# A delta-rule scan whose decay rows come by a repeating load, and a router whose transposes stand inside the next tile's products

## The chip, the cores and the metric

The kernel runs on one core of one Trainium2 chip. The metric is the device time of one execution in microseconds (us), the median over runs. The engines are TensorE (PE, with its weight loads as PEld), VectorE (DVE), ScalarE (ACT), GpSimd (POOL) and SyncE (SP). Each runs its own instruction list in order, and they wait for one another by semaphores. Transfers (DMA) are issued from the lists of SP and ACT.

## The reference

One layer of a hybrid backbone over 1024 latent tokens and 256 context tokens of width 1024. A normed and modulated input is projected and mixed by three branches: a gated delta rule that is scanned in both directions in chunks of 64 tokens, a windowed attention and a linear recurrence. The branches are gated, summed and projected, and added to the input. A second norm feeds a router of 16 experts, each of which takes its best 128 tokens.

```python
gb = jnp.cumsum(blocks(g), axis=-1)                       # decays inside a chunk
diff = gb[..., :, None] - gb[..., None, :]
decay = jnp.where(incl, jnp.exp(jnp.where(incl, diff, 0.0)), 0.0)
k_beta = kb * betab[..., None]
a_mat = jnp.where(strict, jnp.einsum('nbhid,nbhjd->nbhij', k_beta, kb) * decay, 0.0)
t_mat = unit_lower_inverse(a_mat)
qk = jnp.einsum('nbhid,nbhjd->nbhij', qb, kb) * decay
...
v_new = u_c - w_c @ s
o = (q_c * jnp.exp(g_c)[..., None]) @ s + qk_c @ v_new
s = s * jnp.exp(g_last)[..., None] + jnp.einsum(
    'bhcd,bhce->bhde', k_c * jnp.exp(g_last - g_c)[..., None], v_new)
...
x = x + mx[2] * ox
hx = modulate(rmsnorm(x, norm2_g[layer]), mx[3], mx[4])
aff = jax.nn.softmax((h @ w_router).astype(F32), axis=-1)
gates, idx = lax.top_k(jnp.swapaxes(aff, 1, 2), cap)
```

Everything is float32. A large product is made of three: both factors are split into a high part, which is a copy in a format that PE multiplies faster, and a low part, the rest, and the high by high, low by high and high by low products are summed.

## The kernel before

The program is a row of stages with a barrier of all engines behind each: `front`, `lru`, `swa`, `gdn_project`, `gdn_scan`, `gdn_finish`, `merge`, `project_out`, `experts`. Inside a stage each engine has a list that is written out by hand. Tokens lie in 10 tiles of 128, two of context (CT) and eight of latents (XT).

`gdn_project` makes q, k and v of the scan and stores them by tiles to DRAM (`gdn_tiles`). It also makes the decays `G.g` and their cumulative sums `G.gb`, 128 tokens by 80 columns: 10 tiles by 2 directions by 4 heads.

`gdn_scan` runs 10 steps. A step takes one tile forward (d = 0) and one backward (d = 1), each of two chunks and four heads. PE's list for a step is: `grams` for each direction, `fill`, `turn_A` for each direction, `fill`, six `power` rounds for the inverse, then the scan over two chunks, with a `fill` behind each part. A fill is a fixed piece of another work, the branch gates' projection (L279 to L281), which has no tie with the scan but its weights: SP loads them, ACT makes the high half (`gate_high`), POOL the low half (`gate_low`, tile `gate_w_low`), ACT copies the results (`copy_gates`) and SP stores them. Which job stands in which fill is a fixed division of 384 k-steps over 140 places.

`grams` first multiplies a matrix of ones with `rows_full`, which POOL makes per step and direction from the decays and a triangle (L1872). The result, in PSUM `bank(d, 1)`, holds every token's cumulative decay on all partitions. `make_diffs` (DVE, L1655 to L1661) subtracts the decay of each partition's token from it. `exps` (ACT, L1756 to L1763) takes exp of the differences twice (D and DT) and of the rows themselves (E). POOL multiplies D into the beta mask `gdns_bm` (L1882). `make_A` (DVE, L1668, L1671) multiplies it with the Grams into `gdns_P` (A) and DT with the q k products into `gdns_QKDT`; `turn_A` (PE, L1532, L1536) turns A, and `first_PT` (ACT, L1768) copies it. `load_tile` (ACT's queue, L1811) loads a tile of the step after next behind the exps.

`project_out` goes over the eight latent tiles. PE makes the products of tile t (L2214: 8 k-steps of three pairs), then routes tile t - 1: it turns h2 in eight transposes (L2186, tile `branch_swa`), turns the probabilities of tile t - 2 (L2202), waits for ACT's copy of h2T (L2228, `keep_turned`) and makes the logits (L2195). ACT's list for tile t is the copy of h2T, the high half of the next tile (L2240, `keep_high`), Square, Sqrt, and the Exp of the softmax of tile t - 1; Square needs no table of its own, Sqrt and Exp load theirs. DVE makes the low half (L2283, `keep_low`), x1 (L2299, L2300, tile `branch_gdn`), h2 (L2308, L2309) and the softmax's small steps (L2274 to L2279).

Of the kernel before, what the change touches and what calls it, by code (L numbers as in the profile page):

```python
# [1061 lines left out]
def gdn_project(core, G):  # L1062
# [12 lines left out]
        "sums_kept", "exps", "dve_steps"))  # L1075
    with ExitStack() as ctx:
# [17 lines left out]
        st = sb("gdn_stats", [P, 4, NT])  # L1094
        block = ctx.enter_context(nc.Block())
# [4 lines left out]
        by_channel = flat[:, 1536:3072]  # L1100
        ab = ps[:, 6, 0:NT * 16].rearrange("p (t c) -> p t c", c=16)
# [18 lines left out]
        def _(sp):  # L1120
# [29 lines left out]
            for b in range(2):  # L1150
                sp.wait_ge(s_ok[b], 16 * C5)
                sp.wait_ge(s_ot[b], 16 * C5)
                sp.wait_ge(s_oz[b], 16 * NZ // 2)

# [13 lines left out]
        def _(pe):  # L1168
# [43 lines left out]
            for c in range(CH):  # L1212
# [11 lines left out]
                if c == 1:  # L1224
                    pe.wait_ge(s_g, 1)
                    for d in range(2):
                        nc.tensor.matmul(sums[:, :, 4 * d:4 * d + 4], core.k("tri128")[:, d * P:(d + 1) * P],
                                         G.g[:, :, 4 * d:4 * d + 4], start=True, stop=True)
                    nc.tensor.matmul(total, core.k("blk"), G.g[:], start=True, stop=True).then_inc(s_sum, 1)
                if 2 <= c <= 2 * C5 + 1:  # L1230
                    turn_back(c - 2)
# [12 lines left out]
        def _(act):  # L1244
# [22 lines left out]
            for c in range(CH + 1):  # L1267
# [39 lines left out]
                if c == 2:  # L1307
                    act.wait_ge(s_gb, 2)
                    nc.scalar.activation(t1[:], G.gb[:], ACT.Exp).then_inc(s_e, 1)
                    nc.scalar.activation(G.el[:], t2[:], ACT.Exp).then_inc(s_e, 1)  # L1310
                if c == CH:
                    high(CH + 2)
# [65 lines left out]
def gdn_scan(core, G):  # L1378
# [11 lines left out]
    names = dict(rows_full=1, grams=1, diffs=1, exp_D=1, exp_DT="latent", exp_rows=1, beta_mask=1, A=1, qkd="latent", A_turned=1,  # L1390
# [3 lines left out]
    s_dve = core.sem("gdns_dve_steps")  # L1394
    GROUPS = 3 * KD
# [5 lines left out]
    with ExitStack() as ctx:  # L1401
# [18 lines left out]
        rows_full = sb("rows_full", [P, 2, GH, GC])  # L1420
        E = sb("E", [P, 2, GH, GC])
        block = ctx.enter_context(nc.Block())
        ident, ones = core.k("ident"), core.k("ones")
# [63 lines left out]
        def _(pe):  # L1487
# [17 lines left out]
            def grams(s, d):  # L1505
                q, t = S[d], tile_of(s, d)
                if s:
                    pe.wait_ge(q["rest"], 2 * s)
                    pe.wait_ge(q["state_kept"], 1 + 2 * s)
# [3 lines left out]
                pe.wait_ge(q["rows_full"], s + 1)  # L1513
                mmul(bank(d, 1), ones, rows_full[d][:].rearrange("p c h j -> p (c h j)"), start=True, stop=True)
# [68 lines left out]
            def scan_v(s, i):  # L1583
                for d in BOTH:
                    pe.wait_ge(S[d]["rest"], 2 * s + i + 1)
                    if i == 0:
                        pe.wait_ge(S[d]["X"], X_STEPS[d] * (s + 1))
                        pe.wait_ge(S[d]["exp_rows"], s + 1)
# [58 lines left out]
        def _(dve):  # L1647
# [3 lines left out]
            def make_diffs(s, d):  # L1651
                q, t = S[d], tile_of(s, d)
                dve.wait_ge(q["grams"], s + 1)
                for c in BOTH:
                    op = v.tensor_tensor(diff[d][HALF[c], :, :], heads(bank(d, 1)[HALF[c], 256 * c:256 * c + 256]),  # L1655
# [7 lines left out]
            def make_A(s, d):  # L1663
                q = S[d]
                dve.wait_ge(q["beta_mask"], s + 1)
# [86 lines left out]
        def _(act):  # L1752
            def exps(s, d):
# [9 lines left out]
                nc.scalar.activation(E[d][:].rearrange("p c h j -> p (c h j)"), bank(d, 1), ACT.Exp).then_inc(q["exp_rows"], 1)  # L1763
# [57 lines left out]

            for s in range(2):
# [28 lines left out]
        def _(pool):  # L1851
            g = nc.gpsimd
            tri_full = core.k("tri128").rearrange("p (d c j) -> p d c j", d=2, c=2)
# [12 lines left out]
            for s in range(NT):  # L1866
                for d in BOTH:
                    q, t = S[d], tile_of(s, d)
                    if s:
                        pool.wait_ge(q["grams"], s)  # L1870
                    for c in BOTH:
                        op = g.tensor_tensor(rows_full[d][:, c], wide(tri_full[:, d, c]), cols(G.g, t, d, GC), ALU.mult)  # L1872
                    op.then_inc(q["rows_full"], 1)
# [264 lines left out]
def project_out(core, mixT, mix_low, w, w_low, wr, rows, affT, h2_dram):  # L2138
# [9 lines left out]
    with ExitStack() as ctx:  # L2148
# [31 lines left out]
        def _(pe):  # L2180
            def route(t):
# [7 lines left out]
                if t:  # L2189
                    turn_probs(t - 1)  # L2190
# [13 lines left out]
            for t in range(XT):  # L2204
# [3 lines left out]
                for k in range(KD):  # L2208
# [3 lines left out]
                    for m, (a, b) in enumerate(((high, w_high), (high, w_low), (low, w_high))):  # L2212
                        for n in range(2):
                            mm = nc.tensor.matmul(ps[:, 2 * (t % 2) + n, :], a, b[:, k, 512 * n:512 * n + 512],  # L2214
                                                  start=(k == 0 and m == 0), stop=(k == KD - 1 and m == 2))
                mm.then_inc(s_mm, 1)
                if t:
                    route(t - 1)
            route(XT - 1)
# [3 lines left out]
        def _(act):  # L2223
# [21 lines left out]
            for t in range(XT):  # L2245
                if t:
                    keep_turned(t - 1)
                if t + 1 < XT:
                    keep_high(t + 1)
# [3 lines left out]
                nc.scalar.activation(junk, x1[:, t % 2, :], ACT.Square, accum_out=st[:, 0:1]).then_inc(s_sq, 1)  # L2253
                act.wait_ge(s_ss, t + 1)
                nc.scalar.activation(st[:, 2:3], st[:, 1:2], ACT.Sqrt).then_inc(s_rt, 1)
                if t:
                    route(t - 1)
# [10 lines left out]
        def _(dve):  # L2268
# [3 lines left out]
            def softmax(t):  # L2272
                dve.wait_ge(s_lg, t + 1)
                v.tensor_reduce(st[:, 5:6], ps[:, 6, 0:NE], AX, ALU.max, negate=True).then_inc(s_mx, 1)  # L2274
                dve.wait_ge(s_ex, t + 1)
                step(v.reciprocal(st[:, 7:8], st[:, 6:7]))
                v.tensor_scalar(pr[:, t % 2, :], pr[:, t % 2, :], st[:, 7:8], None, ALU.mult).then_inc(s_pr, 1)
                dve.wait_ge(s_pt, t + 1)
# [11 lines left out]
            for t in range(XT):  # L2290
# [19 lines left out]
                if t:  # L2310
                    softmax(t - 1)
            softmax(XT - 1)
# [277 lines left out]
def program(nc, io):  # L2590
# [3 lines left out]
    with ExitStack() as whole:  # L2594
# [6 lines left out]
        core.gdn_dram = dram("gdn_tiles", [NT, P, 4, GH, P])  # L2601
        core.z_dram, core.gy_dram = dram("gdn_z_silu", [P, C5, SEQ]), dram("lru_gated", [P, C5, SEQ])
# [101 lines left out]
```

## Time and profile before

| | |
|---|---|
| median of 3 runs | 2880.01 us (2879.81 to 2882.12) |
| profiled execution, own time | 2881.5 us |
| its span, first to last instruction | 2879.3 us |
| PE busy | 2555.8 us, 89% of the span |
| DVE, ACT, POOL busy | 1881.2, 1411.2, 1277.4 us |
| mean granted clock of PE | 0.945 |
| scan stage | 764.7 to 1342.5 us |
| output projection | 1542.2 to 1673.0 us |
| experts | 1674 to 2879 us |

Busy time is summed over the span. The granted clock is a share of PE's 2.4 GHz, and 0.5 is its other level, 1.2 GHz. In timeline rows a bracket gives how long the engine had been idle before the instruction and which instruction ended that.

### The profile page before, as it was taken

What the parts mean: (1) busy time and instruction counts of PE and PEld (TensorE: products, weight loads), DVE (VectorE), ACT (ScalarE), POOL (GpSimd) and SP (SyncE); (2) the same over time, 40 slices, a digit from 0 to 9 for tenths busy, and PEclk for the clock granted to TensorE, in tenths of its full rate; (3) what the DMA queues carried; (4) which work ended last, traced back from release to release, by engine and by line L of the source; (5) the groups of instructions that cost most, each with busy time, mean ns of one, the idle gap of its engine ahead of it and who ended that gap; (6) DMA issues with size and microseconds to landing.
All of it is one profiled execution on the core that took longest, in us unless ns stands there. A gap on an engine that the chain in (4) does not pass through costs nothing. (4 is left out here: it accounts for less than half of the span.)

```text
span 2879.3 us, 43662 instructions
## 1 busy us (share of the span) xinstructions
PE 2555.8 (89%) x17998; PEld 2021.4 (70%) x17998; DVE 1881.2 (65%) x1848; ACT 1411.2 (49%) x1366; POOL 1277.4 (44%) x523
## 2 busy tenths in 40 slices
PE   5876989899798999997998917999999999999998
PEld 3644867688576776675776716888888888888886
DVE  6566566465133333334445385899999999999997
ACT  5465156354222222222433324666666666666664
POOL 1232200212213332231541035877777777777775
PEclk8987989999899999998998958999999999999999
DMA  6243000123322222222551246999999999999995
GB/s 248 81 135 138 1 1 2 53 75 105 114 75 75 79 104 74 71 79 86 226 183 70 92 190 241 371 374 375 372 371 375 377 368 373 375 372 373 377 374 186
DMA packets 102925, 576.51 MB, mean 200 GB/s; under 512 B 9973, under 2 KB 45941, under 8 KB 74618
## 3 DMA queue, kind: packets, MB, share of 16 engines
q1 hardware_dynamic: 94714, 535.60, 49.0%
q0 software_dynamic: 4608, 16.78, 2.4%
q10 hardware_dynamic: 3456, 22.02, 2.0%
q8 instruction: 111, 1.82, 0.3%
q14 instruction: 36, 0.29, 0.0%
HBM read 530.85 MB, written 43.52 MB: 199 GB/s over the span
## 5 line engine op out<-in xcount | busy, mean ns | idle before, releaser
L2533 DVE TENSOR_TENSOR moe_w_low<-moe_w,moe_w_high_sb 128x3072 fp32r<-128x3072 f32 x189 | 910.7, 4831 | 93.0 <-ACT moe_w_high_sb L2486 93.0
L2378 POOL TENSOR_TENSOR moe_w_low<-moe_w,moe_w_high_sb 128x1024 fp32r<-128x1024 f32 (+1 forms) x192 | 768.1, 4059 | 402.2 <-ACT moe_w_high_sb L2486 400.8
L2486 ACT CAST moe_w_high_sb<-moe_w 128x4096 fp32r<-128x4096 f32 x192 | 699.2, 3641 | 157.8 <-PE ps L2407 144.7
L2407 PE MATMUL ps<-moe_w_high_sb,moe_xT_high 128*128 128x512 f32 x1024 | 404.9, 395 | 24.0 <-POOL moe_w_low L2378 19.7
L2407 PE MATMUL ps<-moe_w_high_sb,moe_xT_low 128*128 128x512 f32 x1024 | 399.9, 391 | 0.0
L2407 PE MATMUL ps<-moe_w_low,moe_xT_high 128*128 128x512 f32 x1024 | 399.8, 390 | 0.0
L2407 PEld LDWEIGHTS ps<-moe_w_high_sb,moe_xT_high 128*128 128x128 f32 x1024 | 192.8, 188 | 72.9 <-POOL moe_w_low L2378 31.2
L2407 PEld LDWEIGHTS ps<-moe_w_high_sb,moe_xT_low 128*128 128x128 f32 x1024 | 192.8, 188 | 40.9
L2407 PEld LDWEIGHTS ps<-moe_w_low,moe_xT_high 128*128 128x128 f32 x1024 | 193.0, 188 | 38.9
L2407 PE MATMUL ps<-moe_w_high_sb,moe_hiddenT_high 128*128 128x512 f32 x512 | 203.7, 398 | 0.0
L2407 PE MATMUL ps<-moe_w_high_sb,moe_hiddenT_low 128*128 128x512 f32 x512 | 199.7, 390 | 0.0
L2407 PE MATMUL ps<-moe_w_low,moe_hiddenT_high 128*128 128x512 f32 x512 | 199.3, 389 | 0.0
L279 PE MATMUL ps<-hT_x_high,gate_w_high 128*128 128x512 f32 x384 | 168.3, 438 | 10.8 <-POOL gate_w_low L1857 8.6
L280 PE MATMUL ps<-hT_x_low,gate_w_high 128*128 128x512 f32 x384 | 153.6, 400 | 0.0
L281 PE MATMUL ps<-hT_x_high,gate_w_low 128*128 128x512 f32 x384 | 152.4, 397 | 0.0
L1165 POOL TENSOR_TENSOR gdn_w_in_low<-gdn_w_in,gdn_w_high 128x1024 fp32r<-128x1024 f32 x16 | 50.6, 3163 | 181.8 <-ACT gdn_w_high L1249 181.8
L2077 POOL TENSOR_TENSOR mix_w_low<-mix_w_branch,mix_w_high_sb 128x512 fp32r<-128x512 f32 x48 | 69.5, 1475 | 114.3 <-ACT mix_w_high_sb L2057 114.3
L1714 DVE SCALAR_TENSOR_TENSOR gdns_S<-gdns_S,gdns_E,ps 128x128 f32<-128x128 f32 x160 | 43.1, 342 | 107.0 <-PE ps L1605 107.0
L1857 POOL TENSOR_TENSOR gate_w_low<-gate_w_sb,gate_w_high 128x1024 fp32r<-128x1024 f32 x12 | 28.3, 2362 | 189.7 <-ACT gate_w_high L1801 189.7
L2407 PEld LDWEIGHTS ps<-moe_w_high_sb,moe_hiddenT_low 128*128 128x128 f32 x512 | 96.1, 188 | 20.5
L2407 PEld LDWEIGHTS ps<-moe_w_low,moe_hiddenT_high 128*128 128x128 f32 x512 | 96.3, 188 | 18.6
L2407 PEld LDWEIGHTS ps<-moe_w_high_sb,moe_hiddenT_high 128*128 128x128 f32 x512 | 96.2, 188 | 18.4
(395 smaller groups left out, 5239.7 us busy)
## 6 DMA issues: line engine op xcount, KB each, us to landing
moe_w<-w_experts SPq DMA_DIRECT2D x192, 2048.0 KB, 9.7
late_w_sb<-w_ada SPq DMA_DIRECT2D x32, 512.0 KB, 4.8
gdns_tiles<-gdn_tiles ACTq DMA_DIRECT2D x16, 1024.0 KB, 5.9
gate_logits<-gain_and_affinities SPq DMA_DIRECT2D x48, 256.0 KB, 2.2
mix_w_branch<-w_mix SPq DMA_DIRECT2D x16, 768.0 KB, 6.5
mix_sigmoids<-gate_logits SPq DMA_DIRECT2D x16, 768.0 KB, 4.3
w_ada_sb<-w_ada SPq DMA_DIRECT2D x8, 1024.0 KB, 12.5
gdn_w_in<-w_cols SPq DMA_DIRECT2D x16, 512.0 KB, 4.2
```

Source lines behind the costliest of these rows:

```text
L279: nc.tensor.matmul(out, a[0], b[0], start=first, stop=False)
L280: nc.tensor.matmul(out, a[0], b[1], start=False, stop=False)
L281: return nc.tensor.matmul(out, a[1], b[0], start=False, stop=last)
L1165: g.tensor_tensor(wl[j % RAW][:], w[j % RAW][:], wh[:, j % 2].bitcast(F32), ALU.subtract).then_inc(s_wl, 1)
L1714: op = v.scalar_tensor_tensor(St[d][:, 1 - i, hd, :], St[d][:, i, hd, :], E[d][:, c, hd, last:last + 1], bank(d, 1)[:, P * hd:P * hd + P], ...
L1857: nc.gpsimd.tensor_tensor(gwl[g % 2][:], gw[g % 2], gwh[g % 2][:].bitcast(F32), ALU.subtract).then_inc(s_gwl, 1)
L2077: nc.gpsimd.tensor_tensor(wl[n % RW][:, g], by_branch(wb[n % RW])[:, g], wh[:, n % 2, g].bitcast(F32), ALU.subtract).then_inc(s_wl, 1)
L2378: g.tensor_tensor(wl[j % RING][:, a:], w[j % RING][:, a:], wh[:, j % SPLIT, a:].bitcast(F32), ALU.subtract).then_inc(s_lop, 1)
L2407: mm = nc.tensor.matmul(out, lhs(a, k), rhs(b, k), start=(first and n == 0 and m == 0), stop=(last and n == len(ks) - 1 and m == 2))
L2486: nc.scalar.copy(wh[:, j % SPLIT, :], w[j % RING][:]).then_inc(s_hi, 1)
L2533: v.tensor_tensor(wl[j % RING][:, 0:DVE_COLS], w[j % RING][:, 0:DVE_COLS], wh[:, j % SPLIT, 0:DVE_COLS].bitcast(F32), ALU.subtract).then_i ...
```

## The change

In `gdn_project` PE turns the cumulative decays once (80 rows of 128), ACT copies them and stores them to a new DRAM tensor. In `gdn_scan` the matrix `rows_full` and the ones product are gone; ACT's queue loads, per step and direction, the four heads' rows of a tile into all 128 partitions from one 2 KB row of DRAM, the first ones at the head of its list and those of step s + 1 behind the exps of step s, where ACT waits for its own exp of the rows. `make_diffs` waits for that load, and `make_A` for the Grams. In `project_out` the routing is cut in pieces, on three engines.

```diff
 gdn_project, PE / ACT
+                if c == 2:
+                    pe.wait_ge(s_gb, 1)
+                    nc.tensor.transpose(rows_ps, G.gb[:].rearrange("p t c -> p (t c)"), core.k("ident")).then_inc(s_rt2, 1)
+                if c == C5:
+                    pe.wait_ge(s_rk, 1)
...
                 if c == 2:
+                    act.wait_ge(s_rt2, 1)
+                    nc.scalar.copy(by_row[:], rows_ps).then_inc(s_rk, 1)
                     act.wait_ge(s_gb, 2)
...
+                    act.wait_ge(s_rk, 1)
+                    act.dma_start(core.gb_dram.rearrange("t d h n -> (t d h) n"), by_row[:]).then_inc(s_rs, 16)
...
 gdn_scan, PE: grams, scan_v
-                    pe.wait_ge(q["state_kept"], 1 + 2 * s)
-                pe.wait_ge(q["rows_full"], s + 1)
-                mmul(bank(d, 1), ones, rows_full[d][:].rearrange("p c h j -> p (c h j)"), start=True, stop=True)
...
-                        pe.wait_ge(S[d]["exp_rows"], s + 1)
...
 gdn_scan, DVE: make_diffs, make_A
-                dve.wait_ge(q["grams"], s + 1)
+                dve.wait_ge(s_rows[d], 16 * (s + 1))
                 for c in BOTH:
-                    op = v.tensor_tensor(diff[d][HALF[c], :, :], heads(bank(d, 1)[HALF[c], 256 * c:256 * c + 256]),
+                    op = v.tensor_tensor(diff[d][HALF[c], :, :], rows[d][HALF[c], :, GC * c:GC * c + GC],
                                          cols(G.gb, t, d, GC)[HALF[c]], ALU.subtract)
...
+                dve.wait_ge(q["grams"], s + 1)
                 dve.wait_ge(q["beta_mask"], s + 1)
...
 gdn_scan, ACT: exps, new load_rows
-                nc.scalar.activation(E[d][:].rearrange("p c h j -> p (c h j)"), bank(d, 1), ACT.Exp).then_inc(q["exp_rows"], 1)
+                nc.scalar.activation(E[d][:], rows[d][:].rearrange("p h (c j) -> p c h j", c=2), ACT.Exp).then_inc(q["exp_rows"], 1)
+                if s + 1 < NT:
+                    act.wait_ge(q["exp_rows"], s + 1)
+                    load_rows(s + 1, d)
...
+            def load_rows(s, d):
+                act.dma_start(rows[d][:].rearrange("p h n -> p (h n)"),
+                              core.gb_dram[tile_of(s, d), d].rearrange("h n -> (h n)").unsqueeze(0).broadcast_to([P, GH * P]))\
+                    .then_inc(s_rows[d], 16)
+
+            for d in BOTH:
+                load_rows(0, d)
...
 gdn_scan, POOL
-                    if s:
-                        pool.wait_ge(q["grams"], s)
-                    for c in BOTH:
-                        op = g.tensor_tensor(rows_full[d][:, c], wide(tri_full[:, d, c]), cols(G.g, t, d, GC), ALU.mult)
-                    op.then_inc(q["rows_full"], 1)
...
 project_out, PE
-            def route(t):
+            def turn_h2(t):
...
-                if t:
-                    turn_probs(t - 1)
+
+            def logits(t):
                 pe.wait_ge(s_tk, t + 1)
...
+                    if k == 4 and t >= 2:
+                        turn_probs(t - 2)
+                    if k == 6 and t:
+                        turn_h2(t - 1)
                 mm.then_inc(s_mm, 1)
                 if t:
-                    route(t - 1)
-            route(XT - 1)
+                    logits(t - 1)
+            turn_probs(XT - 2)
+            turn_h2(XT - 1)
+            logits(XT - 1)
             turn_probs(XT - 1)
 project_out, ACT
             for t in range(XT):
+                if t + 1 < XT:
+                    keep_high(t + 1)
                 if t:
                     keep_turned(t - 1)
-                if t + 1 < XT:
-                    keep_high(t + 1)
...
                 nc.scalar.activation(junk, x1[:, t % 2, :], ACT.Square, accum_out=st[:, 0:1]).then_inc(s_sq, 1)
+                if t:
+                    route(t - 1)
                 act.wait_ge(s_ss, t + 1)
                 nc.scalar.activation(st[:, 2:3], st[:, 1:2], ACT.Sqrt).then_inc(s_rt, 1)
-                if t:
-                    route(t - 1)
 project_out, DVE (softmax cut into largest, probs, keep_column)
                 v.tensor_tensor(x1[:, b, :], x1[:, b, :], x[:, b, :], ALU.add).then_inc(s_x1, 1)
+                if t:
+                    largest(t - 1)
...
+                if t:
+                    probs(t - 1)
...
-                if t:
-                    softmax(t - 1)
-            softmax(XT - 1)
+                if t >= 2:
+                    keep_column(t - 2)
```

The next rows are instruction lists, first of PE at the head of a scan step before, from the last gate products on (L281, L279) through the ones product (L1514) and the Grams (L1518, L1521).

```order
L281 MATMUL ps<-hT_x_high,gate_w_low_6549 128x512
L1514 MATMUL ps<-gdns_rows_full,tables 128x512
L1518 MATMUL ps<-gdns_tiles 64x64 x2
L1521 MATMUL ps<-gdns_tiles 64x64 x2
L1518 MATMUL ps<-gdns_tiles 64x64 x2
L1521 MATMUL ps<-gdns_tiles 64x64 x2
```

The same place of the change, where the Grams are L1529 and L1532.

```order
L281 MATMUL ps<-hT_x_high,gate_w_low_6557 128x512
L1529 MATMUL ps<-gdns_tiles 64x64 x2
L1532 MATMUL ps<-gdns_tiles 64x64 x2
L1529 MATMUL ps<-gdns_tiles 64x64 x2
L1532 MATMUL ps<-gdns_tiles 64x64 x2
```

The ones product, once for each direction, is gone from PE, and nothing stands in its place.

ACT in the same step before: D, DT and E for one direction, then for the other, the two tile loads, and the copies behind `turn_A`.

```order
L1756 ACTIVATE gdns_D<-gdns_D 128x256
L1758 ACTIVATE gdns_DT<-gdns_DT 128x256
L1763 ACTIVATE gdns_E<-ps 128x512
L1756 ACTIVATE gdns_D<-gdns_D 128x256
L1758 ACTIVATE gdns_DT<-gdns_DT 128x256
L1763 ACTIVATE gdns_E<-ps 128x512
L1811 DMA gdns_tiles<-gdn_tiles 128x2048 x2
L1768 COPY gdns_XP<-ps 128x4x64 x2
```

ACT in the same step of the change.

```order
L1767 ACTIVATE gdns_D<-gdns_D 128x256
L1769 ACTIVATE gdns_DT<-gdns_DT 128x256
L1774 ACTIVATE gdns_E<-gdns_rows 128x512
L1837 DMA gdns_rows<-gdn_decay_rows 128x512
L1767 ACTIVATE gdns_D<-gdns_D 128x256
L1769 ACTIVATE gdns_DT<-gdns_DT 128x256
L1774 ACTIVATE gdns_E<-gdns_rows 128x512
L1837 DMA gdns_rows<-gdn_decay_rows 128x512
L1825 DMA gdns_tiles<-gdn_tiles 128x2048 x2
L1782 COPY gdns_XP<-ps 128x4x64 x2
```

E is read from SBUF, and a load of rows stands behind each E: the first ahead of the other direction's exps, both ahead of the tile loads and the copies.

PE in the output projection before: the last k-step of a tile's products, the transposes of h2 and of the probabilities, the logits, and the next tile.

```order
L2214 MATMUL ps<-out_w_high,out_mix_high 128x512 x2
L2214 MATMUL ps<-out_w_low,out_mix_high 128x512 x2
L2214 MATMUL ps<-out_w_high,mixT_low 128x512 x2
L2186 MATMUL ps<-tables,branch_swa 128x128 x8
L2202 MATMUL ps<-tables,out_probs_sb 16x128
L2195 MATMUL ps<-router_w,out_h2T 128x16 x8
L2214 MATMUL ps<-out_w_high,out_mix_high 128x512 x2
```

PE at the same place of the change, from the end of k-step 4 of a tile.

```order
L2217 MATMUL ps<-tables,out_probs_sb 16x128
L2229 MATMUL ps<-out_w_high,out_mix_high 128x512 x2
L2229 MATMUL ps<-out_w_low,out_mix_high 128x512 x2
L2229 MATMUL ps<-out_w_high,mixT_low 128x512 x2
L2229 MATMUL ps<-out_w_high,out_mix_high 128x512 x2
L2229 MATMUL ps<-out_w_low,out_mix_high 128x512 x2
L2229 MATMUL ps<-out_w_high,mixT_low 128x512 x2
L2201 MATMUL ps<-tables,branch_swa 128x128 x8
L2229 MATMUL ps<-out_w_high,out_mix_high 128x512 x2
L2229 MATMUL ps<-out_w_low,out_mix_high 128x512 x2
L2229 MATMUL ps<-out_w_high,mixT_low 128x512 x2
L2210 MATMUL ps<-router_w,out_h2T 128x16 x8
```

The transposes moved ahead of the last k-step, and the logits alone stand between two tiles.

## Rows read from the trace of the kernel before

**Rows 1.** Busy time by stretch: us, each engine, PEclk, DMA share, GB/s

```profile
764.70:1342.50 577.80, 530.08 (x7717) 399.64 (x7718) 208.19 (x614) 155.66 (x338) 167.38 (x160) 0.97 0.22 80
1542.20:1673.00 130.80, 114.12 (x537) 94.59 (x535) 55.12 (x86) 45.46 (x68) 0.00 (x0) 0.87 0.24 89
1591.50:1595.00 3.50, 3.50 (x9) 2.79 (x10) 2.25 (x3) 1.20 (x3) 0.00 (x0) 0.51 0.11 47
1239.80:1243.30 3.50, 3.50 (x15) 2.77 (x9) 0.42 (x1) 0.38 (x1) 3.50 (x4) 0.52 1.00 421
```

**Rows 2.** Waits of PE in the scan: us together, times, longest

```profile
PE ps L1532 <- DVE gdns_QKDT L1671: 9.6, 16, 1.0
...
PE ps L279 <- POOL gate_w_low L1857: 8.6, 2, 4.3
```

**Rows 3.** Timeline of PE in scan step 6: start, us, line, tile, count

```profile
1112.16 1.02 PE L1514 MATMUL ps<-gdns_rows_full,tables 128*128 128x512 f32 x2
...
1115.25 0.34 PE L1518 MATMUL ps<-gdns_tiles 128*64 128x64 f32 x4
...
1116.34 0.50 PE L279 MATMUL ps<-hT_x_high,gate_w_high 128*128 128x512 f32 x1
...
1119.04 0.68 PE L1532 MATMUL ps<-tables,gdns_P 64*64 64x64 f32 x16 [0.34 <-DVE gdns_QKDT L1671]
1120.30 0.27 PE L1532 MATMUL ps<-tables,gdns_P 64*64 64x64 f32 x2 [0.58 <-DVE gdns_QKDT L1671]
...
1120.92 0.50 PE L279 MATMUL ps<-hT_x_high,gate_w_high 128*128 128x512 f32 x1
```

**Rows 4.** Timeline of DVE in scan step 6

```profile
1110.09 1.28 DVE L1726 COPY gdn_tok_out<-ps 128x512 f32<-128x512 f32 x2
1114.32 0.86 DVE L1655 TENSOR_TENSOR gdns_v_new<-ps,gdn_gb 64x256 f32<-64x256 f32 x2 [2.94 <-PE ps L1521]
```

**Rows 5.** Timeline of ACT in scan step 6

```profile
1116.63 0.58 ACT L1763 ACTIVATE gdns_E<-ps 128x512 f32<-128x512 f32 x1
1118.14 0.42 ACT L1756 ACTIVATE gdns_D<-gdns_D 128x256 f32<-128x256 f32 x1 [0.93 <-DVE gdns_DT L1661]
```

**Rows 6.** Timeline of POOL in steps 6 and 9 of the scan

```profile
1118.63 0.73 POOL L1882 TENSOR_TENSOR gdns_bm<-gdns_bm,gdns_D 128x256 f32<-128x256 f32 x1 [1.40 <-ACT gdns_D L1756]
...
1289.34 2.35 POOL L1857 TENSOR_TENSOR gate_w_low<-gate_w_sb,gate_w_high 128x1024 fp32r<-128x1024 f32 x1 [11.69 <-ACT gate_w_high L1801]
```

**Rows 7.** The tile loads (ns, min/median/max) and the timeline of step 0

```profile
L1811 ACTq DMA_DIRECT2D gdns_tiles<-gdn_tiles x20: 326/367/767, 764.7 to 1237.6; - x20
...
DMA to landing us min/median/max: 4.7/6.8/11.4
...
774.59 1.28 ACT L1756 ACT_TABLE_LOAD   x1
...
787.73 0.50 PE L279 MATMUL ps<-hT_x_high,gate_w_high 128*128 128x512 f32 x1
```

**Rows 8.** Timeline of PE in the output projection, one tile

```profile
1591.50 1.19 PE L2214 MATMUL ps<-out_w_high,out_mix_high 128*128 128x512 f32 x2 [0.34 <-DVE mixT_low L2283]
...
1604.07 1.04 PE L2186 MATMUL ps<-tables,branch_swa 128*128 128x128 f32 x8
...
1606.21 1.96 PE L2195 MATMUL ps<-router_w,out_h2T 128*128 128x16 f32 x16 [0.99 <-ACT out_h2T L2228]
1608.50 1.14 PE L2214 MATMUL ps<-out_w_high,out_mix_high 128*128 128x512 f32 x2 [0.34 <-DVE mixT_low L2283]
```

**Rows 9.** Timeline of DVE and ACT in that tile of the output projection

```profile
1608.28 1.22 DVE L2299 TENSOR_TENSOR branch_gdn<-ps,mod_rows_sb 128x1024 f32<-128x1024 f32 x1
...
1611.95 1.28 ACT L2255 ACT_TABLE_LOAD   x1
1613.25 0.20 ACT L2255 ACTIVATE out_stats<-out_stats 128x1 f32<-128x1 f32 x1
...
1616.34 0.27 ACT L2235 ACTIVATE out_probs_sb<-ps,out_stats 128x16 f32<-128x16 f32 x1 [1.59 <-DVE out_stats L2274]
```

More of the change, by code:

```diff
@@ L1075, in gdn_project @@
         "sums_kept", "exps", "dve_steps"))
+    s_rt2, s_rk, s_rs = (core.sem("gdng_rows_" + n) for n in ("turned", "kept", "stored"))
     with ExitStack() as ctx:
@@ L1094, in gdn_project @@
         st = sb("gdn_stats", [P, 4, NT])
+        by_row = sb("gdn_decay_by_row", [NT * 8, P])
         block = ctx.enter_context(nc.Block())
@@ L1100, in gdn_project @@
         by_channel = flat[:, 1536:3072]
+        rows_ps = flat[0:NT * 8, 1536:1536 + P]
         ab = ps[:, 6, 0:NT * 16].rearrange("p (t c) -> p t c", c=16)
@@ L1153, in _ @@
                 sp.wait_ge(s_oz[b], 16 * NZ // 2)
+            sp.wait_ge(s_rs, 16)
         @block.gpsimd
@@ L1388, in gdn_scan @@
     LEVELS = 6
-    names = dict(rows_full=1, grams=1, diffs=1, exp_D=1, exp_DT="latent", exp_rows=1, beta_mask=1, A=1, qkd="latent", A_turned=1,
+    names = dict(grams=1, diffs=1, exp_D=1, exp_DT="latent", exp_rows=1, beta_mask=1, A=1, qkd="latent", A_turned=1,
                  PT=LEVELS - 1, Pk=LEVELS - 1, X=LEVELS, powers=LEVELS, scaled=1, qe="latent", ks=2, rest=2,
@@ L1394, in gdn_scan @@
     s_dve = core.sem("gdns_dve_steps")
+    s_rows = [core.sem(f"gdns_rows{d}") for d in range(2)]
     GROUPS = 3 * KD
@@ L1419, in gdn_scan @@
         St = sb("S", [P, 2, GH, P])
-        rows_full = sb("rows_full", [P, 2, GH, GC])
+        rows = sb("rows", [P, GH, P])
         E = sb("E", [P, 2, GH, GC])
         block = ctx.enter_context(nc.Block())
-        ident, ones = core.k("ident"), core.k("ones")
+        ident = core.k("ident")
         md, mdt, strict = (core.k(n).rearrange("p (d j) -> p d j", d=2) for n in ("md", "mdt", "strict"))
@@ L1852, in _ @@
             g = nc.gpsimd
-            tri_full = core.k("tri128").rearrange("p (d c j) -> p d c j", d=2, c=2)
             def gate_low(g):
@@ L2270, in _, with largest, probs @@
             step = Serial(dve, s_dve)
-            def softmax(t):
+            def largest(t):
                 dve.wait_ge(s_lg, t + 1)
                 v.tensor_reduce(st[:, 5:6], ps[:, 6, 0:NE], AX, ALU.max, negate=True).then_inc(s_mx, 1)
+            def probs(t):
                 dve.wait_ge(s_ex, t + 1)
@@ L2277, in softmax, with keep_column @@
                 v.tensor_scalar(pr[:, t % 2, :], pr[:, t % 2, :], st[:, 7:8], None, ALU.mult).then_inc(s_pr, 1)
+            def keep_column(t):
                 dve.wait_ge(s_pt, t + 1)
@@ L2309, in _ @@
                 v.tensor_tensor(h2[:, b, :], h2[:, b, :], rows[:, 2, :], ALU.add).then_inc(s_h2, 1)
-                if t:
-                    softmax(t - 1)
-            softmax(XT - 1)
+                if t >= 2:
+                    keep_column(t - 2)
+            keep_column(XT - 2)
+            largest(XT - 1)
+            probs(XT - 1)
+            keep_column(XT - 1)
             dve.wait_ge(s_ak, XT)
@@ L2601, in program @@
         core.gdn_dram = dram("gdn_tiles", [NT, P, 4, GH, P])
+        core.gb_dram = dram("gdn_decay_rows", [NT, 2, GH, P])
         core.z_dram, core.gy_dram = dram("gdn_z_silu", [P, C5, SEQ]), dram("lru_gated", [P, C5, SEQ])
```

## The prediction

> **What bounds the kernel now.** I read the stages first [rows 1]. The scan stage of the delta rule takes 577.8 us and TensorE (PE) is busy for 530.1 of them at a granted clock of 0.97: PE is its bound, and what can be won is PE work that disappears or a wait of PE that ends sooner. The stage of the output projection takes 130.8 us, PE busy 114.1, clock 0.87: again PE, but part of its time at a lower clock. The experts behind them only start earlier or later; the diff does not touch them.
>
> In the scan, the chain of waits shows who ends PE's idle time [rows 2]: sixteen waits at L1532 (`turn_A`), 9.6 us together, for the products of `make_A` on VectorE (DVE), and two of 4.3 us for a gate weight's low half from GpSimd (POOL). The timeline of step 6 shows why `turn_A` waits [rows 3 to 6]. PE begins the step at 1112.16 with the ones product of direction 0 and its Gram products, then those of direction 1, until 1116.34. DVE finished the old step's output at 1111.37 (1110.09 plus 1.28), then stood 2.94 us until the first Grams ended, since `make_diffs` reads the decays which that ones product spread over the partitions. Behind it come exp on ScalarE (ACT), the beta mask on POOL, `make_A`, and only then `turn_A` at 1119.04 and, after 0.58 more, 1120.30. Gate products fill 1116.34 to 1118.7. The next gate product is at 1120.92: 8.76 us from the step's start.
>
> In the output projection one tile of PE lasts from 1591.50 to 1608.50 [rows 8]: 17.0 us, made of products until 1604.07 (12.57), transposes of h2 and probabilities (1.15, as 1606.21 less 1604.07 less the wait), 0.99 of waiting for ACT's copy of h2T, router products 1.95, and 0.34 of waiting for `keep_low`. In the first 3.5 us of the products the granted clock is 0.51, that is 1.2 of 2.4 GHz [rows 1]; the next tile's first row (1.14 for a pair) begins the same way. Before each fall PE had 4.4 us of transposes, waits and router products. Half of 3.5 us, 1.7, is thus lost; at full clock the products would take 10.9.
>
> **The scan, part by part.** Each step loses two ones products of PE. From 1115.25 to 1116.34 one direction's Grams take 1.09, both 2.18; of the 4.18 us from 1112.16 to 1116.34 the ones products therefore are 2.0. Nothing replaces them on PE. The fill that follows does not shrink, so this comes off the path in full: 2.0 in each step from 1 to 9, 18.0.
>
> DVE no longer needs PE: `make_diffs` of direction 0 can start at 1111.4 in step 6, 2.9 us sooner against the clock and 0.9 ahead of the Grams. The chain exp, mask, `make_A`, `turn_A` takes 2.78 us from exp of direction 1 to the next fill (1118.14 to 1120.92) [rows 3, 5]. Placed on the new schedule, that exp starts about 2.8 after the step's start and A of direction 1 is ready at about 4.3, when the 2.18 of Grams and 2.1 to 2.4 of fill end. So nearly all of the `turn_A` waits go too: 9.6 over nine steps, about 1.1 a step. I take 2.0 + 1.1 = 3.1 for the five steps 3, 5, 6, 7 and 8: 15.5. In steps 2, 4 and 9 POOL is still busy with a gate weight's low half: in step 9 from 1289.34 for 2.35 us [rows 6], some 3.5 after the step's start; two masks of 0.74, A and its turning follow, so the next fill is at about 6.5 instead of 8.8: 2.3 each, 6.9. In step 1 I count the ones products alone: 2.0.
>
> Step 0: PE reaches its fill after `turn_A` at 787.73. The decays will have landed some 11 us after 764.7 at worst [rows 7], ahead of exp's table, which ACT holds from 774.59 for 1.28 us [rows 7]. From there the same chain gives a fill at about 781, a gain of 6.4; a part of PE's products then runs at the lower clock that it has on waking. Ends 3 and 6.4, and I take 4.7.
>
> In step 8 the clock is at 0.52 for 3.5 us after `turn_A` [rows 1], which costs 1.7. Without the waits ahead of it I expect no fall: 1.7. In step 6 the stretch up to 1120.92 had no such fall.
>
> New on ACT: 2 loads before the scan and 18 in it, each behind a wait for ACT's own exp of the rows (0.58 [rows 5]). The nearest row is the tile load of the same queue, 0.33 shortest, 0.37 median, 0.77 longest [rows 7]. Behind the first of the two stands exp of direction 1, behind both the loads of tiles and the copy `first_PT`. Work of 0.4 at one place per step lies partly behind the fill; I take 1.0 off in all, ends 0 and 7 (0.77 at each of nine steps). The load itself (256 KB) is issued a step ahead, 50 us, against a longest landing of 11.4 [rows 7]. POOL loses four products a step, which was no bound. Scan: 15.5 + 6.9 + 2.0 + 4.7 + 1.7 - 1.0 = 29.8; bounds 18.0 + 3.0 = 21 and 18.0 + 9.6 + 6.4 + 1.7 = 35.7.
>
> **The decay rows** cost gdn_project a transpose on PE (eight of them with the probabilities took 1.15 [rows 8]), one copy of ACT (a 256-column pass took 0.42 [rows 5]) and one store, whose issue is hidden behind ACT's later work. I take 0.4, ends 0 and 1.
>
> **The output projection.** h2's transposes and the probabilities' now stand between products, so the copy of h2T, which now holds PE up for 0.99, has the last k-step (1.4) to be done in; `keep_high` comes first on ACT, so `keep_low` is early. Both waits go, 1.33. Is h2 in time? In the tile before, x1 starts at 1608.28 and h2 is complete by 1616.2, ahead of the Exp at 1616.34 [rows 9]: 7.9 us. The change puts the Exp table (1.28, the price of the load at 1611.95) and the Exp (0.27 and its sum, 0.4) between Square and Sqrt: h2 is ready 9.8 us after the products' end. PE wants it after 1.95 of logits, 21 of 24 pairs (9.5) and 0.13, at 11.6. The margin is 1.8 us.
>
> The clock is my choice. After the change PE's thin work is cut into 0.9 of transposes, 1.4 of products, 2.0 of logits, instead of 4.4 in one piece; I take it to stay at 2.4 GHz. A tile is then 10.9 + 1.05 + 1.95 = 13.9, 3.1 less than 17.0, in six tiles 18.6. Against it: the first h2 turns inside tile 1's products (0.9), and the last h2 comes 0.5 later by the Exp and its table before the last Sqrt. Net 17.2; bounds 7 (clock falls as before) and 19.
>
> The Trainium skill, TensorE: Matmul & The Clock Gate, Part 4: PE-mode transpose, says that a transpose doesn't count as PE work for the clock the way a product does. By it the clock may fall in each tile as now and the sum be 2843, which is the second rival; by the rows it is 2833. The trace agrees so far as the falls follow the transposes.
>
> The Trainium skill, ScalarE: Activation LUTs, What ACT_TABLE_LOAD costs, puts each change of tables at 2.66 us with a drain. By that h2 would come at 12.6, one us late in each tile. For the change to Sqrt the trace disagrees: the load at 1611.95 took 1.28 and the Sqrt stood at 1613.25 [rows 9].
>
> **Sum.** 29.8 + 17.2 - 0.4 = 46.6. From the profiled execution's own 2881.5 that leaves 2834.9. It was 1.5 over the median of the runs shown (2880.0), so I expect 2833.4, given as 2833.
>
> **Rivals.**
> 1. As worked out, 0.55.
> 2. The clock falls in every tile of the projection as before: 1.7 x 6 = 10.2 back, 2843. For it: all tiles from the second on do so now, and 2.9 us of transposes and logits remain in each. Against: 1.4 us of dense products lie between. 0.20.
> 3. The issue and ACT's wait for itself keep exp of direction 1 late, and `turn_A` waits as now. Only ones products and 3.0 of step 0 are won: 21 - 29.8 = 8.8 back, 2842. 0.12.
> 4. A change of tables costs more than its load: ahead of the Exp at 1616.34 ACT was idle for 1.59 behind DVE, which can hide as much [rows 9]. If both changes now cost 1.6 more, h2 comes at 13.0 and PE waits 1.4 in seven tiles: 2843. The Sqrt, which stood right behind its load, speaks against. 0.03.
> 5. The gate weights become the scan's bound. They already held PE up twice for 4.3 [rows 2]. If the stream took the same time, the scan would win nothing: 2863. Against: only two of 24 weight groups, and a split of 2.4 on POOL. 0.05.
> 6. Slower. A load that repeats one 2 KB row into 128 partitions holds ACT's queue at its issue, with exp, the tile loads and `first_PT` behind it. It decides at 46.6 / 18 = 2.6 us per issue beyond the cover; at 3.0 (54 in all) the time is 2887. Against: 0.77 is the longest issue in the row. 0.05.
>
> 0.2% of the time, 5.8 us, is about what a measurement can tell from no change. All but the sixth are faster: 0.95; the sixth splits into 0.02 the same and 0.03 slower. The likeliest case's own range is 2825 to 2841. The upper bounds of both gains (35.7 + 19, less 0.4) give 2826; I go a little further down for what I missed; upward I go past cases 2 and 3 together, 2852. Range 2820 to 2854.
>
> **What would show it.** Right, if the first exp of a step starts about two us earlier relative to its first Gram, the waits at `turn_A` fall from 9.6 to under 4, the scan takes 548, one tile of the projection takes 13.9 with PE's clock at 1.0, and the projection takes about 113.6. Wrong, if products of the projection stand at half clock, if ACT's issues of the new load last over 0.8, if `turn_A` still waits for `make_A`, or if the gate weights' waits grow.

## The result and the profile after

The changed kernel takes 2854.87 us, median of 4 runs (2852.89 to 2854.96), against 2879.91 for the kernel before in the same runs: a ratio of 0.9917, 95% interval 0.9905 to 0.9929. It is faster by 25 us where 46.6 were forecast, and the time lies just above the range. The profiled execution took 2854.96, its span 2853.2.

The stages show where the rest went. The table is made from the traces: the scan from DVE's first clearing of the state to the end of PE's last gate product, the output projection from its first product to the first step of the top-k behind it. So measured the projection begins 13.6 ahead of the window of [rows 1] and is longer than the 130.8 there.

| kernel, profiled execution | scan | output projection |
|---|---|---|
| before | 578.5 | 145.6 |
| forecast for the change | 548.7 | 128.4 |
| change | 560.9 | 135.6 |

The scan gave 17.6 of 29.8, the projection 10.0 of 17.2. The scan starts 0.4 later, the size forecast for the decay rows; but in the profiles of all the kernels here its start lies anywhere from 763.9 to 767.2, so these two can't show it. The unchanged products between scan and projection came out 2.8 longer, at a clock of 0.90 on average instead of 0.92, and the rest, the experts above all, was some 1.7 shorter.

Busy time by stretch in the change, columns as in [rows 1]; the third is one tile of the projection:

```profile
765.10:1326.20 561.10, 513.33 (x7680) 396.02 (x7680) 220.86 (x614) 156.39 (x339) 146.62 (x120) 0.97 0.26 91
1513.40:1648.00 134.60, 116.21 (x584) 96.01 (x584) 67.54 (x90) 54.11 (x77) 12.17 (x4) 0.93 0.24 88
1554.40:1569.70 15.30, 13.90 (x75) 11.51 (x75) 7.08 (x12) 6.24 (x9) 0.00 (x0) 1.00 0.28 104
```

PE has 17 us less work in the scan, as the ones products went, but DVE has 13 more (208.2 to 220.9) though its instructions are the same in number. In the tile PE works 13.9 us, the forecast cycle, at a granted clock of 1.00; the cycle is 15.3.

The waits of PE in the change, to be set beside [rows 2]:

```profile
PE ps L2217 <- DVE gain_and_affinities L2304: 15.2, 6, 8.3
...
PE ps L1543 <- DVE gdns_QKDT L1682: 11.6, 11, 2.7
...
PE ps L279 <- POOL gate_w_low L1877: 8.6, 2, 4.3
...
PE ps L1565 <- issue: 6.1, 6, 1.7
```

Three things stand there. `turn_A` (now L1543) waits 11.6 us in eleven waits instead of 9.6 in sixteen, and one of them lasts 2.7. The probabilities' transpose (L2217) waits for `keep_column`, where nothing waited before; its longest, 8.3, is the end of the last tile. And the power rounds (L1565) have six gaps that end with no event of the profile ("issue"), 6.1 us instead of 2.5 in three. The row of the kernel before, where the power rounds are L1554:

```profile
PE ps L1554 <- issue: 2.5, 3, 1.6
```

In an undisturbed step the chain came as forecast. DVE's differences in step 6 of the change, beside [rows 4], and ACT's exps with the new load, beside [rows 5]:

```profile
1098.37 1.28 DVE L1737 COPY gdn_tok_out<-ps 128x512 f32<-128x512 f32 x2
1099.57 0.84 DVE L1665 TENSOR_TENSOR gdns_v_new<-gdns_rows,gdn_gb 64x256 f32<-64x256 f32 x2
1100.44 0.43 DVE L1670 TENSOR_TENSOR gdns_D<-gdns_v_new,tables 128x256 f32<-128x256 f32 x1
...
1102.00 0.84 DVE L1670 TENSOR_TENSOR gdns_D<-gdns_v_new,tables 128x256 f32<-128x256 f32 x1
```

```profile
1101.24 0.42 ACT L1767 ACTIVATE gdns_D<-gdns_D 128x256 f32<-128x256 f32 x1 [6.68 <-DVE gdns_DT L1671]
...
1102.51 0.33 ACTq L1837 DMA_DIRECT2D gdns_rows<-gdn_decay_rows  x1
1103.21 0.42 ACT L1767 ACTIVATE gdns_D<-gdns_D 128x256 f32<-128x256 f32 x1 [0.73 <-DVE gdns_DT L1671]
```

PE's first Gram of that step stood at 1100.53 and the fill behind `turn_A` came 5.53 later, instead of 8.76. So it was in steps 3, 5, 6 and 8. In steps 2, 4, 7 and 9 it came 9.61, 7.72, 7.90 and 8.11 after the first Gram (before: 8.92, 8.78, 8.75, 8.78). These are the four steps in which POOL has a low half to make at the head. DVE and POOL there, step 2 of the change:

```profile
881.58 0.85 DVE L1665 TENSOR_TENSOR gdns_v_new<-gdns_rows,gdn_gb 64x256 f32<-64x256 f32 x2
882.46 2.53 DVE L1670 TENSOR_TENSOR gdns_D<-gdns_v_new,tables 128x256 f32<-128x256 f32 x1
884.91 0.41 DVE L1671 TENSOR_TENSOR gdns_DT<-gdns_v_new,tables 128x256 f32<-128x256 f32 x1
```

```profile
882.32 2.39 POOL L1877 TENSOR_TENSOR gate_w_low<-gain_and_affinities,gate_w_high 128x1024 fp32r<-128x1024 f32 x1 [16.72 <-ACT gate_w_high L1815]
885.86 0.82 POOL L1897 TENSOR_TENSOR gdns_bm<-gdns_bm,gdns_D 128x256 f32<-128x256 f32 x1 [1.15 <-ACT gdns_D L1767]
```

A D instruction that takes 0.43 elsewhere took 2.53 and ended just behind POOL's low half (884.71). In steps 4 and 9 it is the second D (2.50 in both), in step 7 the first pair of differences (2.42). The same step of the kernel before, DVE and POOL:

```profile
891.87 0.86 DVE L1655 TENSOR_TENSOR gdns_v_new<-ps,gdn_gb 64x256 f32<-64x256 f32 x2 [1.39 <-PE ps L1521]
892.76 0.84 DVE L1660 TENSOR_TENSOR gdns_D<-gdns_v_new,tables 128x256 f32<-128x256 f32 x1
```

```profile
890.94 2.37 POOL L1857 TENSOR_TENSOR gate_w_low<-gain_and_affinities,gate_w_high 128x1024 fp32r<-128x1024 f32 x1 [15.35 <-ACT gate_w_high L1801]
```

There the differences, which read PSUM, ran beside the low half in their usual 0.86, and only the D, which has both inputs in SBUF, was stretched to 0.84 until POOL was done. It seems that waiting for PE had kept most of DVE's SBUF work out of POOL's way; an experiment below tests it.

### The profile page after: what moved, and what is told of

It reads as the page before. It is cut to its first block and busy times, and to the rows that moved or that the text cites. A ratio compares the mean times of both kernels' runs of the same rounds, so it can differ in the third digit from the quotient of the medians.

```text
span 2853.2 us, 43540 instructions
## 1 busy us (share of the span) xinstructions
PE 2526.0 (89%) x17959; PEld 2007.2 (70%) x17959; DVE 1893.1 (66%) x1848; ACT 1414.8 (50%) x1369; POOL 1260.0 (44%) x483
## 3 DMA queue, kind: packets, MB, share of 16 engines
q8 instruction: 111, 1.82, 0.3%
## 5 line engine op out<-in xcount | busy, mean ns | idle before, releaser
L279 PE MATMUL ps<-hT_x_high,gate_w_high 128*128 128x512 f32 x384 | 169.4, 441 | 10.3 <-POOL gate_w_low L1877 8.6
L281 PE MATMUL ps<-hT_x_high,gate_w_low 128*128 128x512 f32 x384 | 153.5, 400 | 0.0
L1877 POOL TENSOR_TENSOR gate_w_low<-gate_w_sb,gate_w_high 128x1024 fp32r<-128x1024 f32 x12 | 28.8, 2402 | 199.5 <-ACT gate_w_high L1815 199.5
```

Source lines behind the costliest of these rows:

```text
L279: nc.tensor.matmul(out, a[0], b[0], start=first, stop=False)
L281: return nc.tensor.matmul(out, a[1], b[0], start=False, stop=last)
```

## The experiments

All ratios are to the kernel before on the same chip; one per cent is 28.8 us. Stage lengths are of the profiled executions. They are mostly sharper than the total: three kernels with the change's scan give 560.9, 561.3 and 560.9, six with its projection lie within 0.1 of 135.6. By the totals alone, of the four single edits that speed the change up only the later tiles stand clear of its own interval.

**The scan alone and the projection alone.** The change cut in two by stages: `gdn_project` and `gdn_scan` of the change with `project_out` of before, and the other way round.

> The decay rows and the scan of the change with the output projection of before. Theory: the change's gain is two sums that do not touch each other, so this one is worth what the scan's own profile gave, about 16 us of the scan less what the unchanged merge behind it lost by its clock (2), 13 to 16 us, and the projection keeps its 17.0 per tile. Rival: the loss against the forecast lies in the projection or behind it, and the scan alone is worth the forecast 29.

> The scan of before with the output projection of the change. Theory: 15.3 us a tile instead of 17.0 from tile 2 on, less 0.9 at the first and 0.9 at the last tile: 10 us, perhaps 1 more. Rival (the forecast): 13.9 a tile, 17 us.

Measured: the scan alone 0.9964 (0.995 to 0.9978), 10 us; scan 561.3, projection 145.2. The projection alone 0.9967 (0.9952 to 0.9982), 9.5 us; scan 577.2, projection 135.6. By the stages both halves gave what they give together, and each missed the gain forecast for it. The scan's gain is a little below the 13 expected as a total, its stage is not.

**The low half behind the masks.** In POOL's list of the change:

```diff
-                gate_lows(STAGES * (s - 1) + 9, STAGES * s)
+                gate_lows(STAGES * (s - 1) + 9, STAGES * (s - 1) + 12)
                 for d in BOTH:
...
                     g.tensor_tensor(bm[d][:], bm[d][:], D[d][:], ALU.mult).then_inc(q["beta_mask"], 1)
+                gate_lows(STAGES * (s - 1) + 12, STAGES * s)
```

> The change, with the low half of those gate weights that POOL made ahead of the masks (four groups, in steps 2, 4, 7 and 9) moved behind the masks. Theory one (DVE and POOL exclude each other while a DVE instruction reads both inputs from SBUF): no D of these steps takes over 0.9 us, the wait of turn_A falls to what it is in steps 3, 5, 6 and 8 (0 to 0.6), the fill behind turn_A is back at 5.5 us in all four, against 9.6, 7.7, 7.9 and 8.1: 7 to 11 us, as the clock may hold too, less up to 1 each if a later DVE instruction or the fill now waits for the low half: 5 to 10 us faster than the change. Theory two (only the mask itself was late in POOL's queue): long D instructions remain and 2 to 4 us are won.

Measured: 0.9893 (0.9878 to 0.9908), 2845.1 us, by the ratios 7 us faster than the change; scan 548.4, 12.5 shorter than the change's. DVE in step 2, and the waits of `turn_A`:

```profile
882.56 0.85 DVE L1665 TENSOR_TENSOR gdns_v_new<-gdns_rows,gdn_gb 64x256 f32<-64x256 f32 x2
883.44 0.43 DVE L1670 TENSOR_TENSOR gdns_D<-gdns_v_new,tables 128x256 f32<-128x256 f32 x1
883.78 0.42 DVE L1671 TENSOR_TENSOR gdns_DT<-gdns_v_new,tables 128x256 f32<-128x256 f32 x1
```

```profile
PE ps L1543 <- DVE gdns_QKDT L1682: 3.9, 6, 0.8
```

The long D is gone, and the fill stands 7.1, 5.6, 6.2 and 5.6 us after the first Gram, against 5.5 expected in all four. In steps 2 and 7 DVE comes later from the old step: its differences start 0.59 behind the first Gram and 0.27 ahead of it, in step 6 of the change 0.96 ahead. In all it is 8.8 us less than in the change, theory one; the other 3.7 lie in the rest of the steps, above all in 2, 7 and 9, whose clock is 1.00 here and was 0.94, 0.97 and 0.97 in the change. The same move in the kernel before:

> The kernel before, with the low half of the same four groups behind the masks. Theory one (what the change lost there is a collision that its earlier D instructions ran into): before, the Grams and the products that spread the decays kept DVE behind POOL anyway, its D took 0.6 to 0.84 in these steps, and the fill behind turn_A stood at 8.8 as in the others; the move is worth less than 1 us. Theory two (the low half was a cost of its own in both): 3 us or more are won here too.

Measured: 1.0006 (0.9997 to 1.0016). The fill behind `turn_A` stood at 8.76 in all four steps, 0.2 less than before in all. In its profile the scan is 574.3, 4.2 shorter than before, but that lies behind the fill in steps 1 and 8 (2.8 and 1.5), where no low half was moved. So the low half cost next to nothing there; the change made it a cost.

**POOL kept busy.** In the change, four repeats of POOL's strict beta product per direction in steps 3, 5, 6 and 8:

```diff
+                for d in BOTH if s in (3, 5, 6, 8) else ():
...
+                    pool.wait_ge(q["state"], 2 * s)
...
+                    for n in range(4):
+                        g.tensor_tensor(bm[d][:], wide(strict[:, d, :]), cols(G.beta, t, d, GC), ALU.mult).then_inc(q["again"], 1)
...
```

> The change, with POOL's strict beta product repeated four times per direction in steps 3, 5, 6 and 8, from the moment that PE has finished the state products of the step before (the result is the same). POOL is then busy, in pieces of 0.6 us, while DVE updates the state and keeps the output (one input in PSUM) and makes the differences, D and DT (both inputs in SBUF). Theory one: the state and output instructions keep their 0.34 and 0.7 us, the differences and D that run into POOL's pieces grow from 0.42 to as much as 1.0 each, though nothing they need is later. Rival (DVE is held up by something else in steps 2, 4, 7 and 9, as late rows): the DVE durations stay as they are, only the masks come later.

Measured in one profiled execution (2863.1 us, scan 567.4, 6.5 longer than the change's): DVE and POOL in step 5.

```profile
1047.73 2.16 DVE L1725 SCALAR_TENSOR_TENSOR gdns_S<-gdns_S,gdns_E,ps 128x128 f32<-128x128 f32 x8 [4.64 <-PE ps L1615]
1049.81 1.28 DVE L1737 COPY gdn_tok_out<-ps 128x512 f32<-128x512 f32 x2
1051.01 1.36 DVE L1665 TENSOR_TENSOR gdns_v_new<-gdns_rows,gdn_gb 64x256 f32<-64x256 f32 x2
1052.40 0.72 DVE L1670 TENSOR_TENSOR gdns_D<-gdns_v_new,tables 128x256 f32<-128x256 f32 x1
1053.04 0.83 DVE L1671 TENSOR_TENSOR gdns_DT<-gdns_v_new,tables 128x256 f32<-128x256 f32 x1
1053.80 1.58 DVE L1665 TENSOR_TENSOR gdns_v_new<-gdns_rows,gdn_gb 64x256 f32<-64x256 f32 x2
```

```profile
1047.02 2.35 POOL L1877 TENSOR_TENSOR gate_w_low<-gate_w_sb,gate_w_high 128x1024 fp32r<-128x1024 f32 x1 [17.75 <-ACT gate_w_high L1815]
1049.34 5.76 POOL L1898 TENSOR_TENSOR gdns_bm<-tables,gdn_beta 128x256 f32<-128x256 f32 x8
```

POOL is busy all through. The state (2.16 for eight) and the output (1.28 for two) take what they take without it, 2.16 and 1.28; the differences took 1.36 and 1.58 a pair instead of 0.84 and 0.85, D 0.72 instead of 0.43, DT 0.83 instead of 0.42. DVE was not idle ahead of any of them: the wait stands inside the instruction's own time. The fill behind `turn_A` went from 5.53 to 7.49 in steps 3, 5 and 8 (7.51 in the last), and to 6.59 in step 6. In step 5 the second D ends 4.28 after the first Gram instead of 2.31, which is the whole of the delay: theory one, and not the masks.

**The probabilities behind h2.** In PE's list of the projection:

```diff
-                    if k == 4 and t >= 2:
-                        turn_probs(t - 2)
                     if k == 6 and t:
                         turn_h2(t - 1)
+                    if k == 6 and t >= 2:
+                        turn_probs(t - 2)
```

> The change, with the probabilities' transpose moved from behind k-step 4 to behind the transposes of h2 at k-step 6. Theory (PE waited there for keep_column of tile t - 3, which stands on DVE behind h2 of tile t - 1): the wait of 1.38 goes in all tiles, a tile takes 13.9, 6 to 7.5 us faster than the change. Rival (the clock or h2 itself is late): h2's transposes now wait instead, and less than 2 us are won.

The place in the change: PE in one tile, and the end of h2 on DVE in the next tile, 15.3 later.

```profile
1562.87 0.27 PE L2217 MATMUL ps<-tables,out_probs_sb 128*16 128x128 f32 x1 [1.40 <-DVE gain_and_affinities L2304]
...
1565.75 1.03 PE L2201 MATMUL ps<-tables,branch_swa 128*128 128x128 f32 x8
...
1568.00 1.85 PE L2210 MATMUL ps<-router_w,out_h2T 128*128 128x16 f32 x16
1569.70 0.71 PE L2229 MATMUL ps<-out_w_high,out_mix_high 128*128 128x512 f32 x2
```

```profile
1576.62 1.23 DVE L2338 TENSOR_TENSOR branch_swa<-branch_swa,mod_rows_sb 128x1024 f32<-128x1024 f32 x1
1577.76 0.27 DVE L2304 COPY gain_and_affinities<-ps 16x128 f32<-16x128 f32 x1
```

`turn_probs(t - 2)` waits until DVE has copied the probabilities of tile t - 3 out of the one bank they share; that copy stands on DVE's list behind h2 of tile t - 1. It ended at 1578.0, and PE turned at 1578.18. Measured: 0.9895 (0.988 to 0.991), 2846.5 us, by the ratios 6 us faster than the change; projection 127.7, 7.9 shorter than the change's. The same rows of PE:

```profile
1563.14 1.03 PE L2201 MATMUL ps<-tables,branch_swa 128*128 128x128 f32 x8
1564.01 0.27 PE L2217 MATMUL ps<-tables,out_probs_sb 128*16 128x128 f32 x1
...
1565.51 1.85 PE L2210 MATMUL ps<-router_w,out_h2T 128*128 128x16 f32 x16
```

No wait is left within a tile, and a tile takes 13.74 (logits start at 1551.77 and 1565.51). The 8.3 at the end of the last tile stays.

**Loads at another place.** Two kernels, from the change: on ACT's list the row loads, or the tile loads, moved behind the first copies of v, some 35 us into the step. For the rows:

```diff
                 for d in BOTH:
                     keep_v(s, d, 0)
                 copy_gates(s, LEVELS, 9)
+                for d in BOTH if s + 1 < NT else ():
+                    act.wait_ge(S[d]["exp_rows"], s + 1)
+                    load_rows(s + 1, d)
```

> The change, with the loads of the next step's decay rows moved on ACT's list from behind each exp of the rows to behind the first copies of v, some 35 us into the step. Theory A (PE's gaps of about 1 us in the power rounds, which end with no event, come because the rows and the tile loads fill the DMA engines for 8 us there, and what PE's instructions need queues behind them): half a megabyte less in the burst, the gaps fall from 6.1 to 3 or less, 2 to 4 us faster than the change. Theory B (the gaps depend on PE's own list alone): they stay at 6, no change of time. Rival three of the prediction (the issue and ACT's wait for itself hold the second exp up): the waits of turn_A in steps 3, 5 and 8 fall by 0.4 or more; if not, they stay at 0.6.

> The change, with the two tile loads of a step (1 MB each) moved to the same later place, the row loads left. Theory A: the DMA engines have only half a megabyte at the head of the step, the gaps in the power rounds go to below 1 us together, 4 to 6 us faster than the change, unless the gaps come back where the tiles now load. Theory B: the gaps stay at 6, no change.

Measured: rows later 0.990 (0.9885 to 0.9916), scan 554.5; tiles later 0.9883 (0.9868 to 0.9898), scan 553.5. PE's gaps with rows later, then with tiles later:

```profile
PE ps L1565 <- issue: 2.0, 3, 0.8
```

```profile
PE ps L1565 <- issue: 0.7, 1, 0.7
```

By the size of the gaps this is theory A, and the other profiles bear it out. The gaps come to 5.7 to 7.4 us in the five kernels that issue 2.5 MB at the head of a step, as the change does; to 2.0 to 3.1 in the five with 2 MB there (the kernel before and two variants of it, rows later, the three edits below); and to 0.7 and 0.8 in the two with the tiles moved. How the loads make a gap stays open. In the change the DMA share is 0.55 to 0.97 in five of the six gaps and 0.07 in the other, but with the rows later it is 0.00 in all three; and in step 6 of the kernel before it is 0.86 from 1119 to 1126.5, and no gap follows. The waits of `turn_A` at 0.6 in steps 3, 5 and 8 stayed with the rows moved, so ACT's issue held nothing up.

**Edits together.** The late low half, the probabilities behind h2 and the later rows; then the tiles later as well.

> The change with the three edits together: late low half, probabilities behind h2, rows later. By the single ones: 8 us for the low half, 6 to 7 for the probabilities, and 2 to 4 or nothing for the rows by theory A or B: 14 to 18 us faster than the change, about 39 to 43 below the kernel before, which is near what was forecast for the change (46.6).

> The three edits and the tile loads at the later place as well. Theory A: the gaps of PE in the power rounds were 2.3 us with the rows alone moved and 0.7 with the tiles alone; with both gone 0 to 1, so 1 to 3 us faster than with the three edits, some 2826. Rival: the later place now holds 2.5 MB and PE waits there, no gain.

Measured: three edits 2829.5 us, 0.9827 (0.9813 to 0.984); scan 542.8, projection 127.7. All four 2828.0 us, 0.9828 (0.9815 to 0.9842); scan 540.5, projection 127.6, gaps 0.8 us in the power rounds. Both are 50 us faster than before, more than the 39 to 43 expected, and 25 faster than the change. By their ratios the single edits add up to 18, by their stages to 26.8 (12.5, 7.9 and 6.4), and together the stages give 26.0 (18.1 and 7.9). The gaps were 2.0 with the rows alone moved; the 2.3 of the last expectation are those of the three edits. Whether the fourth edit is worth anything is not settled by the total.

## Why the prediction was wrong

The mechanism of the change was read rightly in its main lines. Two steps failed, the price of the scan steps with a low half at the head and the tile of the projection without a wait; and PE's gaps were a cost put at nothing.

**The scan, steps with a late low half.** I took 2.3 in steps 2, 4 and 9, and 3.1 in step 7, whose low half (at 1174.28 in the kernel before) I passed over: 10.0 in all, with the low half counted as a delay of the mask in POOL's queue. They gave 1.9; with the low half moved behind the masks they gave 10.7. The step that failed is that DVE's instructions keep their durations when they are moved. I had [rows 6], which shows when POOL is busy, and took D and DT at their usual 0.42 beside it. The row of the kernel before that says otherwise, D at 0.84 under the low half, is above. The experiments show the rule for these instructions from three sides: with the low half away the long D is gone; in the kernel before, where DVE came later and read PSUM, the same move was worth nothing; and with POOL kept busy, of the instructions ahead of the masks only those with both inputs in SBUF grow. The Trainium skill, SBUF — State Buffer, Who interferes with whom, states it: a DVE instruction with two SBUF inputs contends with a GpSimd instruction that reads SBUF, one with at most one SBUF input, outside the modes in which DVE uses two ports, does not. By it and [rows 6] the collision could have been forecast. A small form of it is in every step: the second D takes 0.84 instead of 0.43, as POOL's first mask runs.

**The scan, other terms.** Steps 3, 5, 6 and 8 gave 12.9 (forecast 12.4), step 1 1.7 (2.0), step 0 6.5 (4.7). ACT's issues were 0.33 each, and in front of the second D's exp ACT was idle for 0.73 behind DVE: the 1.0 set aside for them was not spent, and the third and sixth rivals fell there. The gaps in the power rounds cost 3.6 more than before, which I had not named: I had asked only whether the new loads would land in time, not what else they might hold up. The experiments show that the gaps follow the loads; that PE waits there for its own instructions is argued, not shown. The Trainium skill, Runtime: NRT & Kernel Launch, Instruction fetch mechanics, says that an engine's sequencer fetches its instructions through a DMA queue of its own while it runs, and that the cost of this at a block's end is mostly hidden. The profile has an instruction queue of 1.82 MB in 111 packets, and these gaps would be where it isn't hidden; the DMA share of 0.00 in the gaps with the rows later doesn't fit a plain queueing behind the loads. The clock, from which I took 1.7 in step 8, gave nothing net: by the steps, the terms above (23.0) less the gaps leave 19.4, and the scan gained 17.6, so that about 1.8 went back. Step 8, now at 1.00, gave 1.2 and step 1 1.1, but step 6 lost 0.4, and steps 2, 7 and 9, whose mean clock was 0.94, 0.97 and 0.97 (1.00 before in each), lost 3.8. With the low half moved these three are at 1.00 again, so this too hangs on it.

**The projection.** The clock stayed at 1.00 from 1517 to the last logits between tiles at 1631, h2 was in time, both old waits went, and PE's work in a tile is the 13.9 forecast. The step that failed is the tile of 10.9 + 1.05 + 1.95, which leaves no wait in it: I followed h2 and h2T, and not the bank of the turned probabilities, for which PE now waits. That wait, 1.38 in five tiles, is 6.9 of the 7.2 missing. The lists showed it: `turn_probs` waits for the copy of the tile before, and the copy had moved to the end of DVE's list for a tile, behind h2. The rival on the clock fell; so did that on the tables (behind the Exp the load of 1.28 and the Sqrt follow without a gap). The last tile's end cost 0.9 instead of 0.5.

**The fifth rival**, the gate weights, showed in no place: PE's two waits of 4.3 stayed as they were.

## What to carry to other kernels

When a change lets an engine start earlier, its instructions are priced at their new time, not at their old duration: look at what runs there on an engine that it contends with (here POOL, for DVE), and whether each instruction reads one input from PSUM or both from SBUF. A wait that disappears may have kept two engines apart. When work is cut in pieces across lists, follow every buffer's release, the small ones too, and ask where in the releasing engine's list that release now stands.

## What the runs showed of the hardware

DVE's instructions on two SBUF inputs grew beside POOL's SBUF products, inside their own recorded time and with no idle time ahead of them in the profile: one of 128 by 256 from 0.43 to 2.53, ending just behind a POOL product of 2.39. With one input in PSUM they kept their time to a hundredth (2.16 for eight, 1.28 for two). POOL's own masks grew from 0.73 to 0.83 beside DVE. And PE's gaps in the power rounds grew with what is loaded at the head of a step: 0.7 and 0.8 us together with the tile loads moved away, 2.0 to 3.1 with the 2 MB of tiles there, 5.7 to 7.4 with half a megabyte of rows as well.
